# Output projection of four prompt tiles as seven block products per pair, and the constants of the first norm loaded earlier

## The diff under test

The four prompt tiles are taken as two pairs. A pair's product is a matrix of two tiles by two halves of 512 columns, with two halves of K: seven products P1 to P7 of 128x512x512 (four matmuls each) in place of eight. VectorE forms the sums of w_out blocks and of mT blocks that they multiply, and adds the products into the rows that hold x. Both tiles of a pair are normalised behind the pair's last product, P3. The two constants of the first norm are loaded right behind the sample tile's x, those of the second norm behind the PLE weights.

```diff
 def later_tasks():
-    t = []
-    for x, i in enumerate(TILE_ORDER):
-        t += [("mix", i)]
-        if x:
-            t += [("x1_T", (TILE_ORDER[x - 1], h)) for h in range(2)]
-    first, final = TILE_ORDER[0], TILE_ORDER[-1]
+    def products(p, *names):
+        return [("mix_pair", (p, name)) for name in names]
+
+    def turns(i):
+        return [("x1_T", (i, h)) for h in range(2)]
+
+    first = TILE_ORDER[0]
+    t = [("mix", first)] + products(0, "P1", "P2", "P6", "P7") + turns(first) + products(0, "P5", "P4", "P3")
+    t += products(1, "P1", "P2", "P6", "P7") + turns(0) + products(1, "P5") + turns(1) + products(1, "P4", "P3")
     t += [("p_T", first), ("ple_gate", first), ("ple_proj", first)]
-    t += [("x1_T", (final, h)) for h in range(2)] + [("router", 0)]
+    t += turns(2) + turns(3) + [("router", 0)]
...
+            load_vectors(("ln2_g", "ln2_b"), 2, w_out_in)
...
-                    sp.wait_ge(later_filled, lat["mix", TILE_ORDER[-1]] + 1)
+                    sp.wait_ge(later_filled, lat["mix_pair", (1, "P3")] + 1)
...
+                elif kind == "mix_pair":
+                    p, name = a
+                    pe.wait_ge(weights_summed, MIX_SUMS + {"P6": (5, 10), "P7": (8, 11), "P3": (8, 12)}.get(name, (0, 0))[p])
+                    lhs, rhs = mix_operands(p, name)
+                    for k in range(4):
+                        mm = nc.tensor.matmul(bank(n, 0), lhs[:, k, :], rhs[:, k, :], start=(k == 0), stop=(k == 3))
...
+            def mix_w_sum(i):
...
+                out, first, second = ((mix_w_sums[0], mix_columns(0, 1), mix_columns(0, 0)),
+                                      (mix_w_sums[1], mix_columns(1, 1), mix_w_sums[0]),
+                                      (mix_w_sums[2], mix_columns(1, 0), mix_w_sums[1]),
+                                      (mix_columns(0, 1), mix_columns(1, 1), mix_columns(0, 1)))[i]
+                v.tensor_tensor(out, first, second, ALU.subtract).then_inc(weights_summed, 1)
...
+            def mix_block(p, f, h, part, product):
+
+                out = res[:, 2 * p + f, 512 * h:512 * h + 512]
+                link(v.scalar_tensor_tensor(out=out, in0=out, scalar=ALPHA, in1=part, op0=ALU.mult, op1=ALU.add))
+                return v.tensor_tensor(out, out, product, ALU.add)
...
+            dve.wait_ge(branch_added, 4 * N_UNITS)
+            for i in range(3):
+                mix_w_sum(i)
+            for i in range(4):
+                mix_row_sum(0, i)
...
-                    if PLACE[a] == 0:
-                        dve.wait_ge(late_in, 96)
+                    mix_w_sum(3)
+                    dve.wait_ge(late_in, 64)
                     layer_norm(a, x).then_inc(x1_ready, 1)
+                    continue
+                elif kind == "mix_pair":
+                    p, name = a
+                    mix_product(n, p, name).then_inc(dve_later, 1)
+                    if p == 0 and name == "P5":
+                        for i in range(4):
+                            mix_row_sum(1, i)
+                    if name == "P3":
+                        wait_emptied(dve, l_owner, n, act_later, dve_later)
+                        for f in range(2):
+                            layer_norm(2 * p + f, res[:, 2 * p + f, :]).then_inc(x1_ready, 1)
                     continue
...
+            dve.wait_ge(w_out_in, 48)
             for i in range(NT):
```

More of the change, by code:

```diff
@@ L324 @@
 BRANCH_PARTS = ((0, 0), (1, 1), (1, 0), (0, 1))
+MIX_SUMS = F_SUMS + 4 * N_UNITS
 def later_tasks():
-    t = []
-    for x, i in enumerate(TILE_ORDER):
-        t += [("mix", i)]
-        if x:
-            t += [("x1_T", (TILE_ORDER[x - 1], h)) for h in range(2)]
-    first, final = TILE_ORDER[0], TILE_ORDER[-1]
+    def products(p, *names):
[5 more added lines that the diff above has]
+    t += products(1, "P1", "P2", "P6", "P7") + turns(0) + products(1, "P5") + turns(1) + products(1, "P4", "P3")
     t += [("p_T", first), ("ple_gate", first), ("ple_proj", first)]
-    t += [("x1_T", (final, h)) for h in range(2)] + [("router", 0)]
+    t += turns(2) + turns(3) + [("router", 0)]
     t += [("p_T", i) for i in TILE_ORDER[1:]] + [("affinity", 0)]
@@ L348, in later_by_act @@
 def later_by_act(kind, a):
-    return kind in ("ple_gate", "router", "affinity", "p_T", "xg_T") or (kind == "x1_T" and a[1] == 1)
+    return (kind == "mix_pair" and a[1] == "P1") or kind in ("ple_gate", "router", "affinity", "p_T", "xg_T") or (kind == "x1_T" and a[1] == 1)
 def pass_owners(p):
@@ L504, in bass_hybrid_decoder_step_kernel @@
         w_out = view(4608, KC, D)
+        mix_w_sums = [view(o, 4, 512) for o in (0, 2048, 12800)]
+        mix_row_sums = [[view(33728 + 1536 * i + 512 * j, 4, P) for j in range(3)] for i in range(2)]
+        mix_kept, mix_low, mix_high = (view(o, 512) for o in (33152, 4096, 19584))
         res = view(46720, NT, D)
@@ L823, in unit_operands, with mix_rows, mix_columns, mix_operands @@
                     "P7": (gate_block(u, 1, 0), x_sums[2])}
+        def mix_rows(p, f, k_half):
+            i = 2 * p + f
+            return mT[:, 4 * k_half:4 * k_half + 4, i * P:(i + 1) * P]
+        def mix_columns(k_half, h):
+            return w_out[:, 4 * k_half:4 * k_half + 4, 512 * h:512 * h + 512]
+        def mix_operands(p, name):
+            sums = mix_row_sums[p]
+            return {"P1": (mix_rows(p, 0, 0), mix_columns(0, 0)), "P2": (mix_rows(p, 0, 1), mix_columns(1, 0)),
+                    "P3": (sums[2], mix_columns(1, 1)), "P4": (mix_rows(p, 1, 1), mix_w_sums[2]),
+                    "P5": (sums[0], mix_w_sums[0]), "P6": (sums[1], mix_w_sums[1]),
+                    "P7": (mix_rows(p, 1, 0), mix_columns(0, 1))}[name]
         def wait_product(eng, u, name):
@@ L1032, in _, with load_vectors @@
             sp.dma_start(w_out, A["w_out"][0].rearrange("(k p) c -> p k c", p=P)).then_inc(w_out_in, 16)
+            def load_vectors(names, k0, signal):
+                for k, name in enumerate(names):
+                    sp.dma_start(ln[:, k0 + k, :], A[name].partition_broadcast(P).rearrange("p o c -> p (o c)")).then_inc(signal, 16)
             sp.wait_ge(branch_added, 4 * N_UNITS)
@@ L1038, in _ @@
                 if PLACE[i] == 0:
[L1039 to L1042, removed]
+                    load_vectors(("ln1_g", "ln1_b"), 0, late_in)
+                    sp.dma_start(router_b, A["router_b"].unsqueeze(0).partition_broadcast(P).rearrange("p o c -> p (o c)")).then_inc(late_in, 16)
+                    sp.dma_start(pick, C["c_pick"]).then_inc(late_in, 16)
             sp.dma_start(router_w, A["router_w"].rearrange("(k p) e -> p k e", p=P)).then_inc(ple_in, 16)
@@ L1047, in _ @@
             sp.dma_start(ple_p, A["ple_w_proj"][0].rearrange("(k p) c -> p k c", p=P)).then_inc(ple_in, 16)
+            sp.wait_ge(w_out_in, 16)
+            load_vectors(("ln2_g", "ln2_b"), 2, w_out_in)
             names = ("expert_w_gate", "expert_w_up", "expert_w_down")
@@ L1534, in _ @@
                 elif kind == "router":
-                    pe.wait_ge(late_in, 96)
+                    pe.wait_ge(late_in, 64)
                     for i in range(NT):
@@ L1943, in _ @@
                     continue
+                if kind == "mix_pair" and a[1] == "P3":
+                    for f in range(2):
+                        root(PLACE[2 * a[0] + f])
+                    continue
                 if not l_owner[n][0]:
@@ L1946, in _ @@
                 act.wait_ge(later_filled, n + 1)
-                if kind == "x1_T":
+                if kind == "mix_pair":
+                    if a[0]:
+                        later_emptied(act, "mix_pair", (0, "P6"))
+                    last = nc.scalar.copy(mix_kept, bank(n, 0))
+                elif kind == "x1_T":
                     i, h = a
@@ L2605, in place_tokens @@
                 return v.memset(e_top, 0.0)
+            def mix_w_sum(i):
+                if i:
+                    dve.wait_ge(weights_summed, MIX_SUMS + i)
+                else:
+                    dve.wait_ge(w_out_in, 16)
+                out, first, second = ((mix_w_sums[0], mix_columns(0, 1), mix_columns(0, 0)),
[3 more added lines that the diff above has]
+                v.tensor_tensor(out, first, second, ALU.subtract).then_inc(weights_summed, 1)
@@ new lines, in mix_row_sum @@
+            def mix_row_sum(p, i):
+                dve.wait_ge(weights_summed, MIX_SUMS + (3, 8)[p] + i)
+                sums = mix_row_sums[p]
+                out, first, second, op = ((sums[0], mix_rows(p, 1, 0), mix_rows(p, 1, 1), ALU.add),
+                                          (sums[1], sums[0], mix_rows(p, 0, 0), ALU.subtract),
+                                          (mix_rows(p, 1, 0), mix_rows(p, 0, 0), mix_rows(p, 1, 0), ALU.subtract),
+                                          (sums[2], mix_rows(p, 0, 1), sums[1], ALU.subtract))[i]
+                v.tensor_tensor(out, first, second, op).then_inc(weights_summed, 1)
@@ new lines, in mix_block, with mix_product @@
```

(22 more changed lines are left out.)

## What the kernel has to compute

```python
def merge_branches(parts, y_conv, y_dil, y_nsa, w_bc, w_bd, w_bn, w_o):
    g = jax.nn.sigmoid(parts['merge_gate'])
    g = g.reshape(g.shape[:-1] + (3, D_MODEL))
    m = g[..., 0, :] * (y_conv @ w_bc) + g[..., 1, :] * (y_dil @ w_bd) + g[..., 2, :] * (y_nsa @ w_bn)
    return m @ w_o

def channel_and_ple(x, mix, p_l, ln1_g, ln1_b, ln2_g, ln2_b, router_w, router_b,
...
    x = layer_norm(x * DEEPNORM_ALPHA + mix, ln1_g, ln1_b)
```

## Where the time went without the edit

| what | value |
|---|---|
| time, median of 3 (lowest to highest) | 1232.49 us (1231.01 to 1234.28) |
| the profiled execution's own time | 1233.64 us |
| its span | 1231.6 us |
| TensorE matmul busy | 1189.5 us, 97% of the span |
| VectorE busy | 474.7 us, 39% |
| ScalarE busy | 223.1 us, 18% |
| share of TensorE in the chain that ended last | 90% |

### Profiler output for the unedited kernel

One profiled execution on the slowest core, in us unless ns is written; L12 is line 12 of the kernel. 1 busy time (PEld: TensorE's weight loads), 2 busy tenths in 40 slices (PEclk: granted clock), 3 DMA queues, 4 the chain that ended last, 5 costly groups with the idle time before them and its releaser, 6 DMA issues.

```text
span 1231.6 us, 16404 instructions
## 1 busy us (share of the span) xinstructions
PE 1189.5 (97%) x6294; PEld 721.0 (59%) x6294; DVE 474.7 (39%) x1271; ACT 223.1 (18%) x564; POOL 129.2 (10%) x221
## 2 busy tenths in 40 slices
PE   7999999999999999999999999999999999999976
PEld 5777777755666667767677777444543334233322
DVE  5485555200277773222354444444511101011116
ACT  1000000100267883323211111001001000000000
POOL 0000035130220003030000000000030000010020
PEclk8999999999999999999999999999899999999998
DMA  9712433270702006553290300820286999999924
GB/s 284 123 54 87 95 111 100 61 213 1 192 9 68 1 2 202 169 165 100 78 291 17 137 1 1 283 98 35 109 258 264 425 427 426 429 424 429 420 96 176
DMA packets 91411, 211.17 MB, mean 171 GB/s; under 512 B 18560, under 2 KB 65280, under 8 KB 85029
## 3 DMA queue, kind: packets, MB, share of 16 engines
q1 hardware_dynamic: 79430, 179.80, 41.4%
q0 software_dynamic: 11904, 30.33, 8.0%
HBM read 191.77 MB, written 16.73 MB: 169 GB/s over the span
## 4 chain that ended last, share of the span: by engine, by line
PE 90%; DVE 4%; DMA 2%; issue 1%; ACT 1%; SPq 1%; POOL 0%; DVEq 0%; ACTq 0%; POOLq 0%
PE ps L1153 16%; PE ps L1607 13%; PE ps L667 11%; PE ps L1466 9%; PE ps L1408 8%; PE ps L1616 6%; PE ps L1164 5%; PE ps L1477 4%; PE ps L1238 3%; PE ps L1273 3%; PE ps L1249 3%; PE ps L1194 1%; PE ps L1343 1%; DMA arena<-c_neg_dram 1%; DMA arena<-c_pick_dram 1%
## 5 line engine op out<-in xcount | busy, mean ns | idle before, releaser
L1153 PE MATMUL ps<-arena 128*128 128x288 f32 x840 | 209.0, 410 | 0.6 <-DVE arena L2048 0.3
L1153 PEld LDWEIGHTS ps<-arena 128*128 128x128 f32 x840 | 160.4, 192 | 46.0 <-issue 2.1
L1607 PE MATMUL ps<-arena 128*32 128x512 f32 (+2 forms) x992 | 154.7, 594 | 0.9 <-DVE arena L2650 0.9
L667 PE MATMUL ps<-arena 128*128 128x512 f32 (+3 forms) x456 | 152.3, 545 | 0.2 <-DVE arena L2621 0.2
L1466 PE MATMUL ps<-arena 128*128 128x288 f32 x448 | 113.5, 406 | 0.5 <-DVE arena L2286 0.5
L667 PEld LDWEIGHTS ps<-arena 128*128 128x128 f32 (+1 forms) x456 | 66.8, 173 | 80.5 <-issue 79.2
L1607 PEld LDWEIGHTS ps<-arena 128*32 128x32 f32 (+2 forms) x992 | 48.2, 121 | 104.8 <-issue 104.7
L1466 PEld LDWEIGHTS ps<-arena 128*128 128x128 f32 x448 | 85.0, 190 | 24.4 <-DVE arena L2286 1.0
L1408 PE MATMUL ps<-arena 128*128 128x288 f32 x384 | 99.0, 408 | 0.0
L1408 PEld LDWEIGHTS ps<-arena 128*128 128x128 f32 x384 | 70.5, 190 | 20.0 <-issue 2.8
L2089 DVE SCALAR_TENSOR_TENSOR arena<-ps,arena 128x288 f32<-128x288 f32 x105 | 47.9, 457 | 82.4 <-PE ps L1153 81.4
(11 more groups left out here) (274 smaller groups left out, 1130.7 us busy)
## 6 DMA issues: line engine op xcount, KB each, us to landing
arena<-expert_w_gate_dram SPq DMA_DIRECT2D x16, 2048.0 KB, 14.3
arena<-expert_w_up_dram SPq DMA_DIRECT2D x16, 2048.0 KB, 18.3
arena<-expert_w_down_dram SPq DMA_DIRECT2D x16, 2048.0 KB, 17.0
arena<-w_in_dram SPq DMA_DIRECT2D x12, 1024.0 KB, 11.8
arena<-w_in_dram SPq DMA_DIRECT2D x4, 2048.0 KB, 11.1
y_d<-arena POOLq DMA_DIRECT2D x11, 512.0 KB, 11.4
arena<-w_in_dram SPq DMA_DIRECT2D x3, 1536.0 KB, 8.3
arena<-x_prompt_dram SPq DMA_DIRECT2D x8, 512.0 KB, 8.3
```

What stands on the lines that cost most here:

```text
L667: return lambda k: nc.tensor.matmul(product_rows(n, i, h)[:, 0:w], lhs(k)[:, i * P:i * P + m], rhs(k, h), start=(k == 0), stop=(k == chunk ...
L1153: mm = nc.tensor.matmul(bank(n, 0)[:, 0:HALF], lhs[:, k, :], rhs[:, k, :], start=(k == 0), stop=(k == 3))
L1607: mm = nc.tensor.matmul(ps[rows, up_bank(p, j), :], xgT[p % 3][:, k, rows], matrix(r, j)[:, k, :], start=(k == 0), stop=(k == KC - 1))
```

## Measured

New time over old: 0.9953, so close to no change.

| | before | after |
|---|---|---|
| time, median of 11 runs each (lowest to highest) | 1232.49 us (1227.88 to 1234.92) | 1225.97 us (1224.03 to 1228.39) |
| the profiled execution's own time, its span | 1233.64, 1231.6 us | 1224.03, 1222.4 us |
| TensorE matmul busy | 1189.5 us | 1179.0 us |
| VectorE busy | 474.7 us | 498.8 us |

The ratio is 0.9953, 95% interval 0.9940 to 0.9965, which is 5.8 us faster (4.3 to 7.4). Pieces of the chain of waits of the kernel after follow (start us, us, what); they answer to the earlier trace rows.

A forecast was written before the change was run, and what follows sets the result against it. The prediction took TensorE to set the pace in this stage. From 1232.5 us it took off 4 for the earlier router and added 0.5 for the clock, giving 1229.0 us, 8 times in 10 between 1225.5 and 1233.0.

The forecast's parts named there:

- the mechanism in the stage: Branch products to router: TensorE sets the pace, sheds about 7 us, and two closing norms give part back.
- the clock at a loss of 0.5 us: Ahead of the router: a longer TensorE idle stretch may cost about 0.5 us more through the clock.
- about 7 us of work off: Prompt products: two pairs drop one eighth each, 3.48 us apiece, so TensorE loses about 7 us of work.
- the last product some 6 us earlier: End of the prompt products: the last one ends at about 834 us instead of about 840.26.
- the way to be slower: Prompt products: VectorE lags, products wait for banks, last norms end about 8 us later, total about 1237 us; slower had 0.11.
- two norms behind the last product: Behind the last product: two norms instead of one, about 1.4 us for the last block and 5.5 each, until 846.
- the router's start at about 850.5 us: Router: begins at about 850.5 us instead of 854.24, after VectorE's PLE addition and two copies.
- gain there of about 4 us: At the router: a gain of about 4 us, carried along by everything behind it.
- wait for TensorE ahead of the router: Ahead of the router: TensorE idles some 5 us, where 2.9 were idle before.
- The early constants pay for the added sums: First norm: a w_out sum delays it by 2.4 us, but earlier constants let it end at about 795 again.

## Afterwards

### Why the prediction was right, and where it was not

The prediction was 1229.0 us in a range of 1225.5 to 1233.0, that is 3.5 us less than before; measured were 1225.97 us, 0.5 us inside the range's lower end, and, by the ratio, 5.8 us less (4.3 to 7.4). The direction and the mechanism in the stage held. The gain was larger than forecast: in the first pair of profiles what exceeds it lies behind the router, where the sum put the clock at a loss of 0.5 us and nothing further on.

**Main cause: TensorE does seven products where it did eight.** From the end of the branch products to the end of the last prompt product it took 65.83 us before and 58.86 after, 6.97 less; the prediction reckoned about 7 us of work off, and the last product some 6 us earlier. Of the 6.97, 1.08 us belong to the early constants: the kernel before with these alone took 64.75 us. The remaining 5.89 (64.75 - 58.86) are what seven products, with their sums, brought. With one product of each pair done twice again, all else as after, the stage up to the router grew by 6.87 us and the time went back to 1232.73 us, level with before. So TensorE's products set the pace up to the last one. Neither VectorE's sums (four of 2.29 and eight of 0.69 us) nor the new waits for banks held them up by much: in the kernel after TensorE waited 0.3 us between the branch products and the last product. The products' wait for banks, which the prediction feared as the way to be slower, was no more than that.

**Given back: two norms behind the last product, as predicted.** The way from the last product to the router grew from 14.01 to 16.75 us. The prediction had put the router's start at about 850.5 us on the old time line; 774.40, where the branch products ended before, and the 75.61 us that the stage to the router took after give 850.0. Its gain there of about 4 us was 4.23. With the norm of each pair's second tile moved ahead of the pair's last product, the stage fell by 2.02 us, which shows that two norms in a row held the router back. The prediction's wait for TensorE ahead of the router, some 5 us, was 5.2. It had not seen that the PLE products would wait 1.9 us for ScalarE, which stands behind the second norm; VectorE hid that.

**The early constants pay for the added sums, as predicted, with more at stake than was reckoned.** With the loads put back into their old place, and all else as after, the products behind the first turn started 2.84 us later and the stage took 80.16 us, 4.55 more than after. The kernel before took 79.84 and 82.20 us there in two profiles, so that seven products without the early loads gained at most 2.0 us of the stage, and against the first profile nothing. Alone, in the kernel before, the early loads took 1.12 us off the stage of the first of these profiles and 3.48 off that of the second. The products and the loads need each other for the 4.2 us. In both profiles in which TensorE waited 1.7 us or more for the first norm (the kernel before a second time, and the kernel after with the old loads), the clock fell to half behind the wait (0.59 from 794 to 798 us, 0.66 from 798 to 802) and cost another 1.7 us.

**Missed: the clock behind the router.** The prediction added 0.5 us to its sum, since a longer wait ahead of the router should keep TensorE's clock down for longer, and put the clock further on at nothing. In its own place this term had the right sign and was too small: from the start of the router to the products behind it TensorE took 5.77 and 5.84 us in two profiles of before, 7.03 and 6.97 in two of after. But the reason given is not borne out, and the sign was luck in part. With an eighth product put back TensorE waited ahead of the router as long as after and took 5.82 us there; with the early constants alone it waited 2.8 us, about as before (2.9), and took 4.46 at the full clock.

The term that was left out lies behind the rank products, small products that follow the router's. There the same 120 matmul records took 54.27 and 54.33 us in the two profiles of before, with half clock in them, and 51.59 and 51.60 in the two of after, at the full clock. From the router to the end, the profile of after is 3.0 us shorter (2.09 + 0.91), not 0.5 longer; some 0.3 of that is a shorter wait for the gathered expert rows.

The Trainium skill (TensorE: Matmul & The Clock Gate, Part 1, "What's actually happening") says that the window in which the clock gate looks at activity runs on freely and does not reset when a kernel starts, so that the point where the clock changes varies. The traces agree as far as the same waits ahead of the router were followed by 7.03 us after and 5.82 us with the eighth product put back. They do not show such a change between two executions of one kernel: in these two stretches both profiles of before, and both of after, agree within 0.1 us. In the stage of the change one profile of before fell to half clock at 794 us (0.59) and the other did not, but its wait there was also the longer one, 1.7 us against 1.0.

**What stays open.** The stage itself accounts for 4.2 us in the first pair of profiles (79.84 and 75.61), and for 6.6 in the second (82.20 and 75.62), where the kernel before lost more to a late norm and to half clock behind it. The time fell by 5.8 us. How often before runs the one way or the other is not shown, and so neither is how much of the 5.8 is left for the clock behind the router. Why the kernel after alone keeps the full clock behind the rank products stays open too. The four variants (the early loads alone in the kernel before; in the kernel after an eighth product put back, one norm of each pair moved ahead, the loads in their old place) all took 53.29 us for the 120 records, 1.7 more than after, whether they did seven products or eight and in the old order of work or the new.

### What to carry to other kernels

Seven block products in place of eight gave most of their eighth here (5.9 of 7 us up to the last product), because TensorE set the pace and VectorE, which forms the sums, had the room for 15 us of them. That held only with the loads that the first norm waits for moved ahead: with these in their old place the stage took 80.2 us in place of 75.6. And such a scheme finishes its blocks together, and what used to be spread behind each tile comes in a row behind the last product: look for the block that is complete before the last product, and start its epilogue there (2.0 us here). Measure a change of a few microseconds by a stage between two landmarks of the trace, since the clock elsewhere moves the whole time by as much, and in more than one profile: the stage of the kernel before took 79.8 us in one and 82.2 in another.

### What the runs showed of the hardware that was not expected

Short waits were enough to bring TensorE down to half clock: behind a wait of 1.7 us for the first norm (granted clock 0.59 in the next 4 us) and behind waits of 2.1 and 0.8 us with small products between them (0.66 from 798 to 802 us), the next products took 1.7 us longer, while behind 1.0 and 0.3 us they did not. It also fell at the rank products, small matmuls of 128x16, in a stretch that the profile counts as fully busy (10.00 of 10 us, granted clock 0.83 to 0.87 in the kernel before). In the kernel after, with the same rank products, it did not (1.00).

The last products of the kernel, eight records behind the gathered expert rows, took 6.03 and 6.26 us in the two profiles of before and 5.37 or 5.38 in the profiles of the kernels with any part of the change, with half clock in all of them (granted clock 0.50 in the two profiles of before and 0.57 to 0.71 in the others, over the 4 us that hold most of these records).

The time of an execution exceeds its span by 2.04 and 2.05 us in the two profiles of before (1233.64 - 1231.6, 1232.65 - 1230.6), and by 1.63 to 1.72 us in the profiles of all changed kernels. So some 0.4 us of the difference lies outside the span; no run tells why.
